# The norms' sums over partitions by column quarters and one transpose, in a three-block network on one core

### What does this kernel compute?

```python
for l in range(DEPTH):                       # DEPTH = 2
    sh1, sc1, g1, sh2, sc2, g2, sh3, sc3, g3 = split(silu(c) @ ada_w[l] + ada_b[l], 9)
    h = rms_norm(x, norm_ffn1[l]) * (1 + sc1) + sh1
    x = x + 0.5 * g1 * swiglu(h, ffn1_w_in[l], ffn1_w_out[l])        # width 2816
    h = rms_norm(x, norm_mix[l]) * (1 + sc2) + sh2
    x = x + g2 * token_mix(h, ...)           # gated unit, sparse attention, projection
    h = rms_norm(x, norm_ffn2[l]) * (1 + sc3) + sh3
    x = x + 0.5 * g3 * swiglu(h, ffn2_w_in[l], ffn2_w_out[l])
x = rms_norm(x, final_norm)
# third block: FFN, mixing (recurrence, block attention, attention to 256 memory tokens), FFN
def rms_norm(x, g):                          # the operation that the change is about
    return x * rsqrt(mean(x * x, axis=-1) + 1e-6) * g
```

### What was edited?

Sums: the ones are now the stationary side, 32 columns of them, and the squares the moving side of 128 columns. Token tile tt goes to partitions 32 tt to 32 tt + 31 of the bank, that is to its own quarter of the array's columns, and tile 7's squares are added to the same bank. Each quarter's 32 rows (lanes) hold the same sums, tokens along the columns. DVE copies the bank's 128 x 128 to `m.lanes`, one transpose (`pe_turn`) brings the tokens back to the partitions, and DVE reads one column of each quarter.

```diff
+def pe_lane_sums(nc, m, bank, x, tiles, first, last):
+    for tt in tiles:
+        mm = nc.tensor.matmul(m.bank[bank][GROUP * tt:GROUP * (tt + 1), 0:P], m.ones[:, 0:GROUP], x[:, tt * P:(tt + 1) * P],
+                              start=first, stop=last)          # GROUP = 32
+    return mm
+def pe_turn_lanes(nc, m, bank, lanes, tiles):
+    rows = GROUP * tiles
+    return nc.tensor.transpose(m.bank[bank][:, 0:rows], lanes[0:rows], m.ident[0:rows, 0:rows])
+def of_lanes(bank, tiles):
+    return bank[:, 0:GROUP * tiles].rearrange("p (t e) -> p t e", e=GROUP)[:, :, 0]
...
@@ Norm.pe_sum
-        for tt in range(tiles):
-            mm = nc.tensor.matmul(m.bank[self.banks[0]][:, tt:tt + 1], m.acc[:, tt * P:(tt + 1) * P], m.one, ...)
-        mm.then_inc(s.ss, 1)
+        pe_lane_sums(nc, m, self.banks[0], m.acc, range(tiles), True, False)
...
+            mm = pe_lane_sums(nc, m, self.banks[0], m.sq[:, 1], range(tiles // 2 * e, tiles // 2 * (e + 1)), False, True)
         mm.then_inc(s.ss, 1)
@@ Norm.dve_rsqrt(self, dve, nc, m, s, between=None, meanwhile=None)
         dve.wait_ge(s.ss, 2 * self.n + 1)
-        dve.drain()
-        nc.vector.tensor_scalar(t, m.bank[self.banks[0]][:, 0:tt], 1.0 / D, EPS, ALU.mult, ALU.add)
-        dve.drain()
+        nc.vector.tensor_copy(m.lanes[rows], m.bank[self.banks[0]][rows, 0:P]).then_inc(s.lanes, 1)
         dve.wait_ge(s.ss, 2 * self.n + 2)
-        nc.vector.scalar_tensor_tensor(out=v, in0=m.bank[self.banks[1]][:, 0:tt], scalar=1.0 / D, in1=t, ...)
-        newton(dve, nc, s.rt, self.n + 1, v, r, t).then_inc(s.dg, 1)
+        nc.vector.tensor_scalar(v, of_lanes(m.bank[self.banks[1]], tt), 1.0 / D, EPS, ALU.mult, ALU.add).then_inc(s.var, 1)
+        newton(dve, nc, s.rt, self.n + 1, v, r, t, meanwhile).then_inc(s.dg, 1)
+    def pe_turn(self, pe, nc, m, s):
+        pe.wait_ge(s.lanes, self.n + 1)
+        pe_turn_lanes(nc, m, self.banks[1], m.lanes, self.tokens // P).then_inc(s.ss, 1)
@@ Norm.dve_scale
-        if k == 0:
+        if k == 0 and self.early:
+            dve.wait_ge(s.rcopy, self.early.e + 1)
+        elif k == 0:
             dve.wait_ge(s.spread, self.n + 1)
@@ Norm.dve_seam
-            self.dve_rsqrt(dve, nc, m, s)
+            self.dve_rsqrt(dve, nc, m, s, meanwhile=lambda: self.early.dve_low(dve, nc, m, s, KD - 2))
+            self.early.dve_low(dve, nc, m, s, KD - 1)
             dve_low(dve, nc, m, s, u + 1, 1, size)
@@ Norm.act_apply
+        if self.early:
+            act.wait_ge(s.spread, self.n + 1)
+            nc.scalar.activation(m.sq[:, 0], m.bank[self.banks[2]][:], ACT.Copy).then_inc(s.rcopy, 1)
         for k in range(KD):
...
-            if self.early and k == KD - 1:
-                act.wait_ge(s.tt, 8 * self.a + KD)
-                nc.scalar.activation(m.sq[:, 0], m.bank[self.banks[2]][:], ACT.Copy)
@@ Early.pe_unit
             if g == self.sums:
                 norm.pe_sum(pe, nc, m, s)
+            if g == self.sums + 1:
+                norm.pe_turn(pe, nc, m, s)
@@ LastFfn.pe_last
         self.mem.pe_sum(pe, nc, m, s)
+        self.mem.pe_turn(pe, nc, m, s)
         out(0)
@@ dve_update
-        if early and d >= 1:
+        if early and 1 <= d < KD - 1:
             early.dve_low(dve, nc, m, s, d - 1)
-        if early and d == KD - 1:
-            early.dve_low(dve, nc, m, s, d)
@@ Layer, Second
-        behind_ffn = dict(sums=4, spread=8)
-        behind_mix = dict(sums=4, spread=8, base=HALF)
+        behind_ffn = dict(sums=4, spread=8, by_row=True)
+        behind_mix = dict(sums=4, spread=8, base=HALF, by_row=True)
-                ... Early(3 * l, 3 * l, u + L_MIX, scale, self.shift(3), sums=4, spread=6, by_row=True)
+                ... Early(3 * l, 3 * l, u + L_MIX, scale, self.shift(3), sums=3, spread=6, by_row=True)
@@ Second.pe
-        self.keys.pe_part(pe, s, range(4, 9))
+        self.keys.pe_part(pe, s, range(4, 5))
+        self.bridge.pe_turn(pe, nc, m, s)
+        self.keys.pe_part(pe, s, range(5, 9))
```

More of the change, by code:

```diff
@@ L63 @@
 S_FFN2 = S_MIX + MIX2_PROJ + 2 * OUT_UNITS
+GROUP = 32
 NEG = -1.0e30
@@ L644, in pe_sum @@
     def pe_sum(self, pe, nc, m, s, between):
-        def columns(bank, at, x, tiles=range(TT)):
-            for tt in tiles:
-                mm = nc.tensor.matmul(m.bank[bank][:, at + tt:at + tt + 1], x[:, tt * P:(tt + 1) * P], m.one, start=True, stop=True)
-            return mm
         pe.wait_ge(s.acc, self.ADDS * (self.q + 1))
-        columns(6, 0, m.acc)
+        pe_lane_sums(nc, m, 6, m.acc, range(TT), True, False)
         pe.wait_ge(s.acc2, self.ADDS)
-        columns(6, TT, m.acc2).then_inc(s.ss, 1)
+        pe_lane_sums(nc, m, 5, m.acc2, range(TT), True, False)
         between()
@@ L656, in pe_sum @@
             pe.wait_ge(s.sq, self.SQUARES * self.q + KD + e)
-            columns(5, 0, m.sq[:, 1], half)
+            pe_lane_sums(nc, m, 6, m.sq[:, 1], half, False, True)
             pe.wait_ge(s.sq2, KD + e)
-            mm = columns(5, TT, m.sq2[:, 1], half)
+            mm = pe_lane_sums(nc, m, 5, m.sq2[:, 1], half, False, True)
         mm.then_inc(s.ss, 1)
@@ L698, in dve_x, with newton @@
                                        in1=m.bank[4][:], op0=ALU.mult, op1=ALU.mult).then_inc(s.y, 1)
-def newton(dve, nc, roots, count, v, r, t):
+def newton(dve, nc, roots, count, v, r, t, meanwhile=None):
     dve.drain()
     nc.vector.reciprocal(t, v)
+    if meanwhile:
+        meanwhile()
     dve.drain()
@@ L1880, in act_spread @@
         if r == 0:
-            act.wait_ge(s.hn, 1)
+            act.wait_ge(s.hn, 2)
         if r >= 2:
@@ L1994, in act @@
         squares(6)
-        act.wait_ge(s.hvar, 1)
+        act.wait_ge(s.hn, 1)
         nc.scalar.activation(m.hr[:], m.hv[:], ACT.Sqrt).then_inc(s.hrt, 1)
@@ L2210, in ring_signals @@
     r.ss = new("ss")
+    r.lanes = new("lanes")
     r.var = new("var")
@@ L2231, in ring_signals @@
     r.bm = new("bank_scaled")
+    r.rcopy = new("roots_copied")
     return r
@@ L2296, in signals @@
         s.hss = new("hss")
-        s.hvar = new("hvar")
         s.hrt = new("hrt")
@@ L2472, in pe @@
         keep_warm(nc, m, norm.warm_bank, norm.warm[0])
-        sums = m.bank[norm.banks[0]]
-        last = m.bank[norm.banks[1]]
         pe.wait_ge(self.sum, 1)
-        for tt in range(TT):
-            nc.tensor.matmul(sums[:, tt:tt + 1], m.acc[:, tt * P:(tt + 1) * P], m.one, start=True, stop=True)
+        pe_lane_sums(nc, m, norm.banks[0], m.acc, range(TT), True, False)
         pe.wait_ge(self.sq, KD)
-        for tt in range(TT):
-            mm = nc.tensor.matmul(last[:, tt:tt + 1], m.sq8[:, KD - 1, tt * P:(tt + 1) * P], m.one, start=True, stop=True)
-        mm.then_inc(s.ss, 2)
+        pe_lane_sums(nc, m, norm.banks[0], m.sq8[:, KD - 1], range(TT), False, True).then_inc(s.ss, 1)
+        norm.pe_turn(pe, nc, m, s)
         norm.pe_spread(pe, nc, m, s)
@@ L2500, in __init__ @@
                       Norm(n + 1, n, n + 1, y0=y + KD, seam=n, warm=quiet,
-                           early=Early(3 * l, 3 * l, u + L_MIX, scale, self.shift(3), sums=4, spread=6, by_row=True)),
+                           early=Early(3 * l, 3 * l, u + L_MIX, scale, self.shift(3), sums=3, spread=6, by_row=True)),
                       Norm(n + 2, n + 1, n + 2, y0=y + 3 * KD, seam=n + 1, warm=quiet,
@@ L2720, in pe @@
         self.norms[1].pe_sum(pe, nc, m, s, lambda: self.values.pe_part(pe, s, range(0, 4)))
-        self.values.pe_part(pe, s, range(4, 9))
+        self.values.pe_part(pe, s, range(4, 5))
+        self.norms[1].pe_turn(pe, nc, m, s)
+        self.values.pe_part(pe, s, range(5, 9))
         self.norms[1].pe_spread(pe, nc, m, s)
@@ L2724, in pe @@
         self.mix.pe(pe, nc, m, s)
-        if not self.norms[2].early:
-            self.norms[2].pe_sum(pe, nc, m, s)
-            self.norms[2].pe_spread(pe, nc, m, s)
         self.ffn2.pe(pe, nc, m, s)
```

54 lines of the change are left out of this document (25 added, 29 removed).

### Where does the old version spend its time?

The page is one execution under the profiler, slowest core; times in us unless marked ns, Lnnn a source line. Parts: engine busy times, 40 slices in busy tenths (PEclk is TensorE's granted clock), DMA queues, the critical chain, the costliest instruction groups (busy, mean ns, idle before and its releaser), DMA issues.

```text
span 2845.8 us, 35588 instructions
## 1 busy us (share of the span) xinstructions
PE 2826.5 (99%) x13673; PEld 2344.4 (82%) x13673; DVE 1586.5 (56%) x2292; ACT 879.9 (31%) x1047; POOL 262.3 (9%) x164
## 2 busy tenths in 40 slices
PE   8999999999999999999999999999999999999999
PEld 6888888888888888888887888888888888888887
DVE  7554568786533565356787752364433457743332
ACT  3222243452222322123345321243212346532121
POOL 0000034520000200002273000000000001100000
PEclk9999999999999999999999999999999999999999
DMA  6543532225523255253321562222322321223231
GB/s 265 207 163 134 186 123 97 68 93 194 190 74 114 93 177 200 105 204 135 99 72 63 191 220 81 102 105 84 106 86 104 114 95 45 75 104 118 74 108 69
DMA packets 63760, 351.22 MB, mean 123 GB/s; under 512 B 7844, under 2 KB 10276, under 8 KB 36264
## 3 DMA queue, kind: packets, MB, share of 16 engines
q1 hardware_dynamic: 62568, 347.91, 34.5%
q10 hardware_dynamic: 1088, 1.97, 0.4%
HBM read 345.78 MB, written 2.10 MB: 122 GB/s over the span
## 4 chain that ended last, share of the span: by engine, by line
PE 94%; DVE 4%; ACT 1%; DVEq 1%; issue 0%; DMA 0%; SPq 0%; ACTq 0%
PE bank L322 30%; PE bank L324 29%; PE bank L323 29%; PE bank L330 1%; PE bank L1334 1%; PE bank L1310 1%; DVE m_mod_big L2423 1%; DVE m_t L462 1%; DVE m_hL L469 1%; DVE m_wL L287 1%; ACT m_wH L294 0%; DMA m_mod_big<-in_ada_w 0%; ACT m_hH L520 0%; DVE m_x L1160 0%; PE bank L1617 0%
## 5 line engine op out<-in xcount | busy, mean ns | idle before, releaser
L322 PE MATMUL bank<-m_hH,m_wH 128*128 128x512 f32 x2464 | 970.6, 394 | 8.0 <-DVE m_wL L287 7.8
L324 PE MATMUL bank<-m_hH,m_wL 128*128 128x512 f32 x2464 | 959.9, 390 | 0.0
L323 PE MATMUL bank<-m_hL,m_wH 128*128 128x512 f32 x2464 | 959.8, 390 | 0.0
L287 DVE TENSOR_TENSOR m_wL<-m_wraw,m_wH 128x2048 fp32r<-128x2048 f32 (+3 forms) x199 | 486.9, 2447 | 548.8 <-ACT m_wH L294 548.6
L294 ACT ACTIVATE m_wH<-m_wraw 128x2048 fp32r<-128x2048 f32 (+3 forms) x231 | 450.5, 1950 | 894.7 <-PE bank L324 892.1
L322 PEld LDWEIGHTS bank<-m_hH,m_wH 128*128 128x128 f32 x2464 | 463.1, 188 | 108.9 <-issue 11.6
L324 PEld LDWEIGHTS bank<-m_hH,m_wL 128*128 128x128 f32 x2464 | 462.9, 188 | 97.3
L323 PEld LDWEIGHTS bank<-m_hL,m_wH 128*128 128x128 f32 x2464 | 463.2, 188 | 95.1 <-issue 1.9
L322 PE MATMUL bank<-m_guH,m_wH 128*128 128x512 f32 x1248 | 489.3, 392 | 0.4 <-DVE m_guL L1487 0.4
L324 PE MATMUL bank<-m_guH,m_wL 128*128 128x512 f32 x1248 | 485.9, 389 | 0.0
L323 PE MATMUL bank<-m_guL,m_wH 128*128 128x512 f32 x1248 | 485.8, 389 | 0.0
(11 more groups left out here) (310 smaller groups left out, 2098.5 us busy)
## 6 DMA issues: line engine op xcount, KB each, us to landing
m_wraw<-in_ffn_in SPq DMA_DIRECT2D x132, 1024.0 KB, 4.8
m_mod_w<-in_ada_w SPq DMA_DIRECT2D x144, 512.0 KB, 4.7
m_wraw<-in_ffn_out_a SPq DMA_DIRECT2D x24, 1536.0 KB, 8.2
m_wraw<-in_ffn_out_b SPq DMA_DIRECT2D x24, 1280.0 KB, 5.7
m_wraw<-in_mix SPq DMA_DIRECT2D x30, 1024.0 KB, 4.8
m_wraw<-in_mix SPq DMA_DIRECT2D x26, 512.0 KB, 3.6
m_mod_big<-in_ada_w SPq DMA_DIRECT2D x16, 512.0 KB, 11.8
m_x<-in_x SPq DMA_DIRECT2D x2, 1024.0 KB, 6.6
```

What stands on the lines that cost most here:

```text
L287: nc.vector.tensor_tensor(m.wL[:, j, 0:size], m.wraw[:, j, 0:size], f(m.wH[:, j, 0:size]), ALU.subtract).then_inc(s.low, 1)
L322: nc.tensor.matmul(out, a[0], b[0], start=first, stop=False)
L323: nc.tensor.matmul(out, a[0], b[1], start=False, stop=False)
L324: return nc.tensor.matmul(out, a[1], b[0], start=False, stop=last)
```

### What were the times without the change?

| what | us |
|---|---|
| three runs, median (lowest to highest) | 2848.95 (2848.57 to 2850.07) |
| the profiled execution, its own time | 2848.61 |
| its span in the trace | 2845.8 |
| PE busy / DVE busy / ACT busy / POOL busy | 2826.5 / 1586.5 / 879.9 / 262.3 |
| mean granted clock of PE, of full speed | 0.997 |

### What happened to the run time?

Change in run time: +0.21%.

| kernel | median us | runs | ratio to before, 95% interval |
|---|---|---|---|
| before | 2849.38 (2847.70 to 2851.03) | 14 | |
| changed | 2855.73 (2854.29 to 2857.50) | 14 | 1.0021 [1.0014, 1.0028] |

The change made the kernel 6.35 us slower, 0.22%; forecast were 2857.4 and slower by more than 0.2%. The interval, 0.14 to 0.28%, shows that it is slower and leaves open on which side of 0.2% it lies. The profiled execution took 2854.29 and is the fastest of the 14; its span is 2852.6, 6.8 more than in the profiled execution before, but only 1.7 instead of 2.8 us lie around the span. The kernel before has 1.8 to 3.4, 2.3 on the mean of the 68 executions measured beside them. So a step in the spans overstates the time against before by 1.1 in the profiled executions and by about 0.6 on the mean.)

A forecast was written before the change was run, and what follows sets the result against it. The prediction took TensorE as the bound, busy 2826.5 of 2845.8 us. Start, seams and memory norm summed to +6.25 on 2848.61, that is 2854.9; with 2.5 for the clock, 2857.4, range 2852.8 to 2860.0.

The forecast's parts named there:

- The gap: Memory norm: PE waits at the transpose for DVE's copy, held behind line 287; +5.24 us, bounds 4.9 to 5.5.
- the fall: Behind the memory norm's idle PE the granted clock falls and matmuls take 0.427 us; cost 2.5, chance 7 in 10.
- Rival 1: Memory norm: the idle stretch comes without a fall of the clock; 2854.9 us, chance 0.23.
- rival 3: Memory norm: the turn doesn't hold PE, idle under 0.5 us; 2849.7 us, chance 0.06.
- the price of the new sums: Norms' sums: a block of 8 matmuls costs 1.28 us against 1.80 before, saving 0.5; a block of 4 saves nothing.
- four abreast: Norms' sums: all four quarters run at once, a block costs about 0.8 us; some 3 us less, chance 0.08.
- norms 1 and 4: Seams from FFN1 to mix: DVE's low half releases PE's rows 0.42 us later; +0.42 each, +0.84 together.
- The bridge: Bridge norm, 16 + 16 old records: sums save 1.0 us, turns and waits for two copies take 1.0; 0 in all.
- Norms 2 and 5: Seams from mix to FFN2: DVE's chain shorter as line 287 starts after GpSimd is done; -0.27 us each, -0.54 together.
- Norm 9: Seam from mix2 to last FFN: +0.8 - 0.6 on DVE, +0.06 us forecast.
- Nothing waits on either: Early units going over by rows: low parts asked for later, high parts freed earlier, and nothing waits on these.
- rival 2: Norms' sums: all quarters run at once; 2854.4 us with the clock's fall, 2851.9 without, chance 0.08.

The follow-up runs named there:

- number 4: Changed kernel with DVE's copy of the memory norm's sums ahead of the last weight unit's low part: 2851.15 us, ratio 1.0008.
- number 5: Changed kernel with the memory norm's copy moved further forward, ahead of the last gate: 2846.71 us in one execution.
- number 1: Changed kernel with the memory norm's transpose issued between the two banks of the first output unit: 2848.39 us against 2848.85, ratio 0.9999.
- number 2: Kernel before with only the memory norm in the new form, its turn right behind its sums: 2854.39 us against 2848.85, ratio 1.0022.
- number 3: Changed kernel with 22 matmuls that nobody reads between the memory norm's sums and its transpose: 2853.05 us, ratio 1.0015.
- number 6: Kernel of number 1 with all sum matmuls but norm 0's on the first quarter, roots replaced by a constant: 2855.59 us in one execution.
- number 7: Kernel of number 1 with the early units of norms 2, 3, 5 and 9 bank by bank again: 2850.45 us in one execution.
- number 10: Kernel of number 9 with the early units of norms 2, 3, 5 and 9 bank by bank: 2844.08 us in one execution.
- number 11: Kernel of number 9 with the second early low part (tile 7) between the copy and the reading of the turned sums: 2843.59 us, ratio 0.9986.
- number 12: Kernel of number 11 with norm 0 and the memory norm in the form of the kernel before: 2845.01 us, ratio 0.9988.
- number 9: Kernel of number 1 with the last two early low parts back ahead of the sums' copy: 2844.68 us, ratio 0.9989.

### Why was the prediction right, and where it was not?

**The memory norm** decided, as the prediction put it, by the mechanism that it gave: DVE's low part holds the copy (numbers 4 and 5), PE's order hands that on (number 1), and nothing else of the change costs it (number 2). The gap was forecast at 5.24: line 344 starts at 1874.87 for line 322's 1869.81, 5.06 later, in a kernel that was 0.12 ahead, which is 5.18, and number 3 gives 5.24 with the clock held; the fall was forecast at 2.5 with a chance of 7 in 10 and cost 2.71, and in number 2, with the same gap, 2.0. That 2.5 came so near is in part luck, since it goes by when in the gap the clock falls. Rival 1 (no fall) and rival 3 (the turn doesn't hold PE) are out.

**The step that failed is the price of the new sums.** I took two halves at a time from the attention's rows and put 1.28 us on a block; it is 0.78. (The sum also counts the late second start, 0.05, twice: its own terms give 1.23.) The argument against "four abreast" was that the two records of one matmul use one quarter and must follow each other. They do: on one quarter records come 0.11 apart (number 6). The same holds of a half in the earlier trace rows, where the trace has the records in pairs, 7 ns apart within a pair and, behind the first, 0.11 from pair to pair, one record of each half; there it had not kept the halves from running side by side, so it was no argument against four quarters. The other quarters work meanwhile, and that is all that it takes: per quarter four records, 0.44, and 0.34 for getting in and out. The sums alone go from 2.07 - 0.34 = 1.73 to 0.44 between one quarter and four. The Trainium skill (TensorEngine Tiling, "Theoretical Speedup") had it: up to four times for a side of 32; the trace agrees. I gave this rival 0.08; its mechanism was there beside the forecast one, not instead of it, and I had cut the cases as if they excluded each other.

**What followed from it.** At norms 1 and 4 the copy came 0.46 earlier than worked out (400.03, less the start's 0.14, against 400.35), and the forecast +0.42 became 0.00 and 0.04. DVE's timeline:
```profile
400.03 0.29 DVE L454 COPY m_lanes<-bank 128x128 f32<-128x128 f32 x1 [1.76 <-PE bank L326]
```
The bridge was forecast at 0: from matmul to matmul its two blocks cost 1.70 each before and 0.66 and 0.68 after, 2.1 saved and not 1.0. Norm 8 likewise.

**Other sizes.** Norms 2 and 5: DVE's 2.83 did fall to 2.29 as forecast, but the chain in front is 1.05 late and not 0.85, since PE now reaches the squares before ACT has them (0.42) and Newton waits for ACT's root. Norm 9: +0.50 against +0.06. The last low part there has 0.53 of idle time in front where I had counted on 0.1 instead of 0.67; ACT's last tile starts 0.28 later than its pattern, and I haven't followed why. Elsewhere 0.19 is left, not 0.1. The start: DVE's chain grew by 0.62 (0.6 forecast), but the load before it came 0.41 earlier in this execution. Over the eleven traces with the new start its step is 0.30 on the mean, over the three with the old one -0.27: 0.57 apart. In all, start and seams were 2.2 us better than forecast, the memory norm 0.2 worse.

**Edits costed at nothing.** "Nothing waits on either" is wrong beside the change's late low parts: there the order by rows is what keeps 3.5 us away (number 7). It is right only with the low parts early (number 10). I had priced the late lows on DVE's chain alone and not looked at when PE asks for them bank by bank.

**In total** the span grew by 6.8 against a forecast 8.75. The medians of the 14 runs differ by 6.35. The changed kernel's median is 1.7 below the forecast and 1.3 above the 2854.4 of rival 2 with the fall, so the total alone doesn't tell the two apart; the rows do, and they are for the rival's sums. In the profiled execution alone the time is 3.1 below the forecast.

### What carries over to other kernels?

A wait added to an in-order engine costs what its partner has queued ahead of the answer, not what the answer takes: a 0.28 us copy cost 8 us here. Moving PE's side by half an output unit made it 0.3; moving DVE's side by one operation still cost 3.9, and by a whole gate more 0.5. Put a round trip (copy, turn, read) where both engines have other work of its length to do, and fill that time with work whose reader comes late (number 11, which got half of what I had put on it). Price edits in pairs: late low parts cost 3.5 us more bank by bank than by rows, early ones the same either way; and with the lows left where they had been the change's seams are 3.3 us better.

### What did the runs show of the hardware?

- Matmuls with a stationary side of 32 columns on four quarters run side by side, two-record float32 matmuls too: 8 of them 0.78 us, entry and exit included (changed kernel, at 399), against 2.07 on one quarter (number 6).
- In one execution PE's 2.14 us of idling were followed by a fall of the granted clock, when PE had been at work again for about 0.7 us (number 4). After 0.39 us there was none (number 5, one execution). With 22 matmuls in the gap there was none either (number 3). After gaps of the same length the clock was low for 6.8 us in two kernels, but fell about 1.7 us earlier in the gap in one, and the matmuls were slow for 4 us there and for 6 in the other, 2.0 and 2.7 us of loss.
- Which of DVE's operations GpSimd stretches (1.23 to 1.78 in number 12, 2.28 to 2.83 at norm 2 of the kernel before and of number 9) depends on which engine begins first, a matter of one or two tenths of a microsecond in numbers 11 and 12, so that a gain ahead of such a place can be lost in it.
